# A product-key expert layer on one core: 640 gathers of expert rows replaced by one pass over the whole table on TensorE

## The chip, the cores and the metric

The kernel runs on one core of a Trainium2 chip (trn2), in one launch. The metric is the device time of that launch in microseconds, the median of three runs. Everything is float32.

## What is computed

Two layers of a streaming encoder, for 256 new frames of one stream (the prompt) and 64 next frames of another (the sample), 320 tokens of 1024 values. Each layer: norm, one input projection, three token mixers (recurrence, pooling, differential attention), each projected and gated, their sum through an output projection, residual; then norm and the experts, residual. The change lies in the merge and in the experts:

```python
g = sigmoid(gates).reshape(B, T, 3, 1024)
m = g[:, :, 0] * (ya @ proj_a) + g[:, :, 1] * (yb @ proj_b) + g[:, :, 2] * (yc @ proj_c)
x = x + m @ w_out
x = x + peer(rmsnorm(x, norm2_g), ...)

def peer(h, wq, subkeys, u, v):          # 8 heads, 128 x 128 = 16384 experts
    q = (hf @ wq).reshape(n, 8, 2, 128)
    s = einsum('nhpd,pkd->nhpk', q, subkeys)
    top_s, top_i = top_k(s, 16)
    cand = top_s[:, :, 0, :, None] + top_s[:, :, 1, None, :]     # 16 x 16
    best_s, best_c = top_k(cand, 16)
    i1, i2 = top_i[:, :, 0][best_c // 16], top_i[:, :, 1][best_c % 16]
    idx, gate = i1 * 128 + i2, softmax(best_s)
    act = gelu(einsum('nd,nhkd->nhk', x, u[idx]))
    return einsum('nhk,nhkd->nd', gate * act, v[idx])
```

So every token uses 8 x 16 = 128 of the 16384 experts of its layer; u and v hold 1024 values for each.

## The kernel before, in words

Tokens lie in three tiles: two of 128 prompt tokens, and the sample's 64, which stand twice (rows 64 to 127 repeat them) so that each copy takes half of the picks. The five engines each run a program written out by hand, and the sync engine (SP) and GpSimd (POOL) ask for the DMAs, in order, with a semaphore wait ahead of each.

A layer has two parts. The front: norm and transposes (`norm_turn`), six input blocks (`first_ff`, `ff`), recurrence and pooling, then eight heads (`head`), with the next head's q, k and v products (`qkv`) inside each. Then the merge and the experts. TensorE does the merge of tile 0 alone first (`gate`, `branches`, `merged_turn`, `first_output`, 256 columns at a time), its norm and its first queries, and starts the experts of tile 0. The merge of the other 192 tokens (`chunk`, `rest_output`) and their queries (`rest_queries`) are put between the experts' steps.

An expert step (`STEPS`, 80 a layer) is four picks: for one tile and head, 128 rows of 8 KB (u and v of one expert behind each other, one row for each token) are gathered by one indirect DMA each into one of 10 to 12 buffers (`UV`, cut from MIX_RINGS, WQKV_E and W). DVE takes the dot of the u half with the token (`dots`), ACT the GeLU, DVE multiplies the gate (`weigh`), ACT spreads the coefficient on a diagonal (DG), and TensorE adds the v half through that diagonal into PSUM (`experts`, as 64 x 64 quarters, four side by side). `gathers` on POOL waits for a buffer that TensorE has left (`uv_free`) and for the indices (`idx_ready`). The picks come from `route` on DVE: 24 units a layer (8 heads x 3 tiles), each in four parts that are put two units ahead of the steps that use them. PE's counts in the profile are twice those of the program: each float32 product is two records.

## Time and profile before

| | |
|---|---|
| three runs | 2523.05, 2525.89, 2527.15 us (median 2525.89) |
| span of the profiled execution | 2515.4 us |
| outside the span, against the median | 10.5 us |
| busy: PE, DVE, POOL, ACT | 76%, 63%, 31%, 27% |
| mean granted TensorE clock | 0.884 |
| DMA | 852.11 MB, 339 GB/s over the span |

The profiled execution has no time of its own beside its span; the median of the runs stands in for it. A busy PE is not PE at its peak, since matmuls overlap; what a product costs is read from a stretch without gaps, as its length over the count. The front of layer 0 lasts to about 250 us, that of layer 1 from about 1257 to 1496 us.

### The profile page before, as it was taken

Reading aid. Unit: us, or ns where it says so; the run is one execution under the profiler, and the core shown is the slowest. Engines: PE = TensorE matmul, PEld = TensorE weight load, DVE = VectorE, ACT = ScalarE, POOL = GpSimd, SP = SyncE. Lnnn points to the kernel's source line nnn. Section 1 sums busy time; section 2 is a strip of 40 time slices with the busy share of each in tenths; the row PEclk is TensorE's granted clock in tenths of the full one; section 3 lists DMA queues with packets and bytes.
Section 4 is the critical chain, followed back from the end, with each engine's and each line's share of the span. In section 5 each row is a group of like instructions: output and inputs, shape, how many; then the busy total and the mean of one; then the engine's idle time right before and its main releaser. Section 6 shows DMA issues by size and latency. Waiting matters only on the chain.

```text
span 2515.4 us, 31102 instructions
## 1 busy us (share of the span) xinstructions
PE 1900.7 (76%) x10724; PEld 1080.3 (43%) x10724; DVE 1588.1 (63%) x4316; ACT 677.1 (27%) x1675; POOL 778.0 (31%) x831
## 2 busy tenths in 40 slices
PE   7999988888787655555599999899777875555554
PEld 6556876654343211111165568866443441111111
DVE  3644156556767787888636531665666678788886
ACT  2423033332213222222333221333322222222223
POOL 0122022333433344444202110232344434444441
PEclk9999999998888778777799999999899988777777
DMA  6135849999999999999742357699999999999996
GB/s 217 66 119 178 317 191 417 417 412 419 419 420 404 415 416 415 413 416 418 317 155 73 131 191 285 254 417 417 409 419 420 419 410 412 420 415 412 413 411 263
DMA packets 156764, 852.11 MB, mean 339 GB/s; under 512 B 19312, under 2 KB 39280, under 8 KB 72640
## 3 DMA queue, kind: packets, MB, share of 16 engines
q0 software_dynamic: 95280, 677.24, 65.2%
q1 hardware_dynamic: 61328, 172.89, 18.8%
q8 instruction: 86, 1.41, 0.2%
q14 instruction: 70, 0.57, 0.1%
HBM read 843.35 MB, written 6.71 MB: 338 GB/s over the span
## 4 chain that ended last, share of the span: by engine, by line
DMA 33%; PE 25%; DVE 12%; issue 8%; PEld 7%; PEldq 6%; POOL 5%; ACT 3%; DVEq 2%; ACTq 0%; SPq 0%; POOLq 0%
DMA MIX_RINGS<-in_peer_uv_dram,IDX 15%; DMA W<-in_peer_uv_dram,IDX 10%; DMA WQKV_E<-in_peer_uv_dram,IDX 7%; PE ps L748 7%; PEldq L992 5%; PEld ps L816 4%; PE ps L1022 3%; POOL MIX_RINGS L697 3%; PE ps L766 3%; DVE MIX_RINGS L1595 2%; DVEq L1436 2%; PE ps L754 2%; DVE W L1595 1%; POOL W L697 1%; PE ps L776 1%
## 5 line engine op out<-in xcount | busy, mean ns | idle before, releaser
L990 PE MATMUL ps<-MIX_RINGS,GC 64*64 64x512 f32 x3200 | 664.4, 756 | 229.8 <-ACT GC L1219 218.3
L697 POOL DMA_INDIRECT MIX_RINGS<-in_peer_uv_dram,IDX x400 | 430.9, 1077 | 768.2 <-PEq L992 450.4
L990 PE MATMUL ps<-W,GC 64*64 64x512 f32 x1456 | 406.6, 751 | 267.3 <-ACT GC L1219 262.1
L990 PEld LDWEIGHTS ps<-MIX_RINGS,GC 64*64 64x64 f32 x3200 | 158.7, 162 | 535.7 <-issue 284.5
L697 POOL DMA_INDIRECT W<-in_peer_uv_dram,IDX x182 | 200.2, 1100 | 410.9 <-PEq L992 361.7
L1595 DVE CUSTOM_DVE_ANT_0 MIX_RINGS<-MIX_RINGS 128x1024 f32<-128x1024 f32 x224 | 269.0, 1223 | 81.7 <-DMA MIX_RINGS<-in_peer_uv_dram,IDX 75.8
L1595 DVE CUSTOM_DVE_ANT_0 MIX_RINGS<-MIX_RINGS,WQKV_E 128x1024 f32<-128x1024 f32 x176 | 213.2, 1225 | 161.1 <-DMA MIX_RINGS<-in_peer_uv_dram,IDX 155.1
L1219 ACT ACTIVATE GC<-twins,WV 128x64 f32<-128x64 f32 x640 | 170.3, 336 | 533.8 <-DVEq L1608 533.8
L990 PEld LDWEIGHTS ps<-W,GC 64*64 64x64 f32 x1456 | 95.8, 163 | 485.8 <-ACT GC L1219 284.0
L1213 ACT ACTIVATE GV<-AV 128x4 f32<-128x4 f32 x160 | 32.9, 205 | 749.4 <-DVEq L1596 749.3
L1595 DVE CUSTOM_DVE_ANT_0 W<-W,MIX_RINGS 128x1024 f32<-128x1024 f32 x126 | 154.0, 1225 | 40.1 <-DMA W<-in_peer_uv_dram,IDX 31.8
L816 PE MATMUL ps<-HT,W 128*128 128x192 f32 x768 | 147.4, 354 | 41.2 <-issue 31.6
L748 PE MATMUL ps<-WQKV_E,HT 128*128 128x384 f32 x512 | 171.5, 489 | 0.0
L816 PEld LDWEIGHTS ps<-HT,W 128*128 128x128 f32 x768 | 140.2, 210 | 48.3 <-issue 48.2
L644 POOL TENSOR_TENSOR rot_a<-MIX_RINGS,ROTT 128x128 f32<-128x128 f32 (+1 forms) x48 | 20.1, 436 | 378.8 <-ACT MIX_RINGS L1182 378.8
L990 PE MATMUL ps<-WQKV_E,GC 64*64 64x512 f32 x464 | 127.9, 674 | 10.2 <-ACT GC L1219 9.1
L748 PEld LDWEIGHTS ps<-WQKV_E,HT 128*128 128x128 f32 x512 | 95.0, 190 | 61.1
L879 PE MATMUL ps<-HT,W 128*128 128x256 f32 x512 | 114.3, 381 | 4.2 <-issue 4.2
L1595 DVE CUSTOM_DVE_ANT_0 W<-W,WQKV_E 128x1024 f32<-128x1024 f32 x56 | 68.5, 1226 | 64.2 <-DMA W<-in_peer_uv_dram,IDX 62.2
L879 PEld LDWEIGHTS ps<-HT,W 128*128 128x128 f32 x512 | 96.0, 190 | 30.3 <-issue 17.9
L697 POOL DMA_INDIRECT WQKV_E<-in_peer_uv_dram,IDX x58 | 60.3, 1039 | 120.7 <-PEq L992 105.7
L1213 ACT ACT_TABLE_LOAD x72 | 92.4, 1283 | 1.3
(276 smaller groups left out, 2789.6 us busy)
## 6 DMA issues: line engine op xcount, KB each, us to landing
W<-in_merge_w_dram SPq DMA_DIRECT2D x40, 1024.0 KB, 5.0
W<-in_merge_w_dram SPq DMA_DIRECT2D x60, 512.0 KB, 14.5
WQKV_E<-in_qkv_w_dram SPq DMA_DIRECT2D x16, 1536.0 KB, 7.4
W<-in_query_w_dram SPq DMA_DIRECT2D x16, 1024.0 KB, 11.7
W<-in_w_in_dram SPq DMA_DIRECT2D x12, 1024.0 KB, 11.6
W<-in_query_w_dram SPq DMA_DIRECT2D x20, 512.0 KB
W<-in_out_w_dram SPq DMA_DIRECT2D x8, 1024.0 KB, 13.7
MIX_RINGS<-in_peer_uv_dram,IDX POOLq DMA_INDIRECT x400, 14.8
```

The costliest lines, as they stand in the source:

```text
L697: pool.indirect_dma_start(UV[r], None, table, bass.IndirectOffsetOnAxis(IDX[:, n % 2, j:j + 1], 0))\
L748: i = pe.matmul(bank(n % 2, 0, 3 * HW), HT[:, c, t * P:(t + 1) * P], WQKV[par][:, c, :], start=c == 0, stop=c == KC - 1)
L754: i = pe.matmul(bank(n % 2, 0, 3 * HW)[k * CHUNK:(k + 1) * CHUNK], HT[:, c, SEQ:SEQ + DEC_SEQ], WQKV[k][:, c, :], start=c == 0, stop=c == ...
L766: i = pe.matmul(two(bank(b, 0, UNIT)), HT[:, c, 0:P], W2[b][:, :, c, :], start=c == 0, stop=c == KC - 1)
L816: m = pe.matmul(to, w[:, r, :], moving[:, r, P:TOK], start=n == 0, stop=n == len(rows) - 1)
L879: i = pe.matmul(bank(4 + 2 * slot, k * UNIT, (k + 1) * UNIT), W2[slot][:, k, c, :], HT[:, c, P:TOKD], start=c == 0, stop=c == KC - 1)
L990: pe.matmul(ps[o:o + CHUNK, n:n + 512], w[r, :], v[r, d * 512:(d + 1) * 512], start=False, stop=False, skip_group_check=True)
L992: pe.drain().then_inc(uv_free.sem, 2)
L1022: i = pe.matmul(bank(4 + n % 2, 0, TOK), W[:, FF_SLOT[u], c, k * P:(k + 1) * P], HT[:, c, 0:TOK], start=c == 0, stop=c == KC - 1)
L1213: act.activation(GV[:, :], AV[:, :], ACT.Gelu).then_inc(gv_ready.sem, 1)
L1219: act.activation(DG[:, p % N_DG, :], twins[:, 0:CHUNK], ACT.Copy, scale=WV[:, j:j + 1])\
L1595: dve.tensor_tensor_reduce(u, u, HN[t], 1.0, 0.0, ALU.mult, ALU.add, AV[:, j:j + 1])
```

## The change

The experts' tables come in another layout (`peer_uT`: u transposed in blocks of 128 experts; `peer_vR`: v in the same blocks, two blocks, a pair, to a load of 1 MB) and are read whole, once a layer, through five slots (`stream`). Nothing is gathered.

- *u half*: for each of 128 blocks, TensorE multiplies all 320 tokens (`activations`, 8 products of 320 columns), ACT takes the GeLU and POOL stores the rows in memory (`s_rows`), four blocks to a store.
- *Gates*: DVE routes a whole tile (`route`, `shares`, `picks`), TensorE turns the picks, and for each token DVE writes two one-hot matrices, 128 picks x 128 keys, the first scaled by the gate (`one_hot`). Their product on TensorE is the token's 128 x 128 gates (`gate_rows`, four tokens to a group, 80 groups a layer, placed after u blocks by `G_AT`). The prompt's go to memory (`g_rows`), the sample's stay (GR).
- *v half*: activations and gates are read back (SIN, GIN), DVE multiplies them (`coefficients`), and TensorE adds all blocks into PSUM (`values` for the two prompt tiles, 8 products of 512 columns a pair; `sample_values`, 4 of 512 columns with 64 output rows, the two blocks of a pair on the two halves).
- *Merge*: one pass for all 320 tokens (`gate`, `branches_ab`, `branch_c`, 40 products of 320 columns for each of 8 column blocks; `merge` on DVE), then `output` and the queries, all before the experts.
- The sample stands once; the small loads of the next layer are asked for in the middle of the v half.

```diff
@@ constants @@
-GROUP = 4
-PICKS_T = (TOPK, TOPK, TOPK // 2)
...
+BLOCKS = N_EXPERTS // P
+PAIRS = BLOCKS // 2
+STREAM = PH + 2 * PAIRS
+SLOT_USES = [FF_USES[i] + len(range(i, STREAM, SLOTS)) for i in range(SLOTS)]
+TOK4 = 4
+GROUPS_T = (P // TOK4, P // TOK4, DEC_SEQ // TOK4)
+GROUPS = sum(GROUPS_T)
+EXP_AT = (6, 47, 88)
+TURN_AT = (12, 52, 92)
+G_AT = (14, 54, 94)
+SPILL = 16
+SPILLS = SEQ // SPILL
+S_CHUNK = 4
+S_CHUNKS = BLOCKS // S_CHUNK
+S_IN = 4
+G_CHUNK = 16
+G_CHUNKS = BLOCKS // G_CHUNK
+LAST = 4
@@ sync @@
-                def chunk_weights(c):
...
+        for m in range(PAIRS):
+            stream(l, PH + m, peer_uT[l, m])
+        for m in range(PAIRS):
+            if m % (G_CHUNK // 2) == 0:
+                j = m // (G_CHUNK // 2)
+                if j == 0:
+                    for i in range(2):
+                        sp.wait_ge(*g_out[i].at(l, SPILLS // 2))
+                elif j == 1:
+                    sp.wait_ge(*pk_ready.at(l, TILES))
+                else:
+                    sp.wait_ge(*c_ready.at(l, (j - 1) * G_CHUNK // 2))
+                sp.dma_start(GIN[j % 2], g_rows[:, :, j * G_CHUNK * SPILL:(j + 1) * G_CHUNK * SPILL]
+                             .rearrange("g p x -> p g x")).then_inc(g_in[j % 2].sem, 16)
+            if m % (S_CHUNK // 2) == 0:
+                c = m // (S_CHUNK // 2)
+                if c < S_IN:
+                    sp.wait_ge(*g_ps.at(l, GROUPS))
+                else:
+                    n = PH + PAIRS + m - (S_IN - 1) * S_CHUNK // 2 - 1
+                    sp.wait_ge(*w_used[n % SLOTS].at(l, nth(n) + 1))
+                sp.wait_ge(*s_out[c % 2].at(l, c // 2 + 1))
+                sp.dma_start(SIN[:, c % S_IN].rearrange("p b t -> p (b t)"), s_rows[c]).then_inc(s_in[c % S_IN].sem, 16)
+            stream(l, PH + PAIRS + m, peer_vR[l, m])
+            if m == PAIRS // 2 and l + 1 < DEPTH:
+                small(l + 1)
@@ gpsimd @@
-            def gathers(l, n):
...
+    def store_g(l, gi):
+        pool.wait_ge(*g_ev.at(l, (gi + 1) * SPILL // TOK4))
+        pool.dma_start(g_rows[gi], GST[:, gi % 2].rearrange("p i t -> p (i t)")).then_inc(g_out[gi % 2].sem, 16)
+    def store_s(l, c):
+        pool.wait_ge(*u_ev.at(l, (c + 1) * S_CHUNK))
+        pool.dma_start(s_rows[c], SST[:, c % 2].rearrange("p b t -> p (b t)")).then_inc(s_out[c % 2].sem, 16)
@@ tensor @@
-            def chunk(l, c, parts=(0, 1)):
...
-            def experts(l, s):
...
+    def gate(l, dc, b):
+        if dc:
+            pe.wait_ge(*sgm_ev.at(l, (dc - 1) * N_BRANCH + b + 1))
+        pe.wait_ge(*mw_in[dc % 2].at(l, dc // 2 + 1))
+        for c in range(KC):
+            i = pe.matmul(bank(b, 0, TOK), MW[dc % 2][:, b, c, :], HT[:, c, :], start=c == 0, stop=c == KC - 1)
+        i.then_inc(gate_ps.sem, 1)
+    def branches_ab(l, dc):
+        if dc:
+            pe.wait_ge(*merged.at(l, dc))
+        for b in range(2):
+            for c in range(RC):
+                pe.matmul(bank(3 + b, 0, TOK), MW[dc % 2][:, 3, b * RC + c, :], YT[:, b * RC + c, :],
+                          start=c == 0, stop=c == RC - 1)
+    def activations(l, b):
+        m, k = divmod(b, 2)
+        n = PH + m
+        if k == 0:
+            pe.wait_ge(*w_in_slot[n % SLOTS].at(l, nth(n) + 1))
+        if b >= 2:
+            pe.wait_ge(*u_ev.at(l, b - 1))
+        for c in range(KC):
+            i = pe.matmul(bank(b % 2, 0, TOK), W2[n % SLOTS][:, k, c, :], HT[:, c, :],
+                          start=c == 0, stop=c == KC - 1)
+        i.then_inc((u_ps, w_used[n % SLOTS])[k].sem, 1)
+    def gate_rows(l, t, k):
+        j = number(t, k)
+        pe.wait_ge(*oh_ready.at(l, j + 1))
+        if j >= 2:
+            pe.wait_ge(*g_ev.at(l, j - 1))
+        for x in range(TOK4):
+            i = pe.matmul(bank(2 + j % 2, x * P, (x + 1) * P), OH[:, j % 2, x, 1, :], OH[:, j % 2, x, 0, :],
+                          start=True, stop=True)
+        i.then_inc(g_ps.sem, 1)
+    def values(l, t, m, tell):
+        n = PH + PAIRS + m
+        c, at = divmod(m, S_CHUNK // 2)
+        for b in range(2):
+            for half in range(2):
+                i = pe.matmul(bank(2 + 2 * t + half), SIN[:, c % S_IN, 2 * at + b, cols_of(t)],
+                              VW[n % SLOTS][:, b, half * 512:(half + 1) * 512],
+                              start=m == 0 and b == 0, stop=m == PAIRS - 1 and b == 1, skip_group_check=True)
+        if tell:
+            i.then_inc(v_ps.sem, 1)
+    def sample_values(l, m):
+        n = PH + PAIRS + m
+        c, at = divmod(m, S_CHUNK // 2)
+        for half in range(2):
+            for b in range(2):
+                i = pe.matmul(bank(6 + half)[b * DEC_SEQ:(b + 1) * DEC_SEQ], SIN[:, c % S_IN, 2 * at + b, SAMPLE],
+                              VW[n % SLOTS][:, b, half * 512:(half + 1) * 512],
+                              start=m == 0, stop=m == PAIRS - 1, skip_group_check=True)
+        i.then_inc(w_used[n % SLOTS].sem, 1)
...
+        for b in range(BLOCKS):
+            activations(l, b)
+            for t in range(TILES):
+                if b == TURN_AT[t]:
+                    picks_turn(l, t)
+            for t, k in groups_at(b):
+                gate_rows(l, t, k)
+        pe.wait_ge(*g_ev.at(l, GROUPS))
+        pe.wait_ge(*pk_ev.at(l, TILES))
+        for m in range(PAIRS - LAST):
+            arrived(l, m)
+            for t in range(2):
+                values(l, t, m, False)
+            sample_values(l, m)
+        for t in range(2):
+            for m in range(PAIRS - LAST, PAIRS):
+                if t == 0:
+                    arrived(l, m)
+                values(l, t, m, m == PAIRS - 1)
+        for m in range(PAIRS - LAST, PAIRS):
+            sample_values(l, m)
+        if l + 1 < DEPTH:
+            norm_turn(l + 1, 0, [0, 1])
+            first_ff(l + 1, slice(0, SEQ))
+            norm_turn(l + 1, 0, [2])
@@ vector @@
-            def dots(l, t, s):
-            def weigh(l, t, g, s):
...
+    def one_hot(l, t, k):
+        j = number(t, k)
+        if k == 0:
+            dve.wait_ge(*pk_ev.at(l, t + 1))
+        if j >= 2:
+            dve.wait_ge(*g_ps.at(l, j - 1))
+        for x in range(TOK4):
+            at = k * TOK4 + x
+            key1, key2, share = (PKT[:, t % 2, i, at:at + 1] for i in range(3))
+            dve.tensor_scalar(OH[:, j % 2, x, 0, :], iota[:, :], key1, share, ALU.is_equal, ALU.mult)
+            dve.tensor_scalar(OH[:, j % 2, x, 1, :], iota[:, :], key2, None, ALU.is_equal)
+        dve.drain().then_inc(oh_ready.sem, 1)
+    def coefficients(l, m):
+        c, at = divmod(m, S_CHUNK // 2)
+        j, i = divmod(m, G_CHUNK // 2)
+        if at == 0:
+            dve.wait_ge(*s_in[c % S_IN].at(l, c // S_IN + 1))
+        if i == 0:
+            dve.wait_ge(*g_in[j % 2].at(l, j // 2 + 1))
+        s = SIN[:, c % S_IN, 2 * at:2 * at + 2]
+        own = s[:, :, 0:SEQ].rearrange("p b (g t) -> p b g t", g=SPILLS)
+        g = GIN[j % 2].rearrange("p g (i t) -> p i g t", i=G_CHUNK)[:, 2 * i:2 * i + 2]
+        dve.tensor_tensor(own, own, g, ALU.mult)
+        dve.tensor_tensor(s[:, :, SAMPLE], s[:, :, SAMPLE], GR[:, 2 * m:2 * m + 2, :], ALU.mult)
+        dve.drain().then_inc(c_ready.sem, 1)
...
+        for q in range(PH):
+            for part in range(4):
+                route(l, 0, q, part)
+        shares(l, 0)
+        picks(l, 0)
+        for q in range(PH):
+            for part in range(4):
+                route(l, 1, q, part)
+                one_hot(l, 0, 4 * q + part)
+        shares(l, 1)
+        picks(l, 1)
+        for q in range(PH // 2):
+            for part in range(4):
+                route(l, 2, q, part)
+                for k in range(2):
+                    one_hot(l, 1, 8 * q + 2 * part + k)
+        shares(l, 2)
+        picks(l, 2)
+        for k in range(GROUPS_T[2]):
+            one_hot(l, 2, k)
+        for m in range(PAIRS):
+            coefficients(l, m)
```

On TensorE, where tile 0's queries end and the experts begin. The names are tiles; L816 is the merge of the other tokens, L858 and L869 queries and key scores, L990 the experts. Before:

```order
L858 MATMUL ps<-HT,MIX_RINGS 128x128 x16
L816 MATMUL ps<-HT,W 128x192 x16
L816 MATMUL ps<-YT_SALL,W 128x192 x8
L869 MATMUL ps<-SKT,QS 128x128 x2
L816 MATMUL ps<-HT,W 128x192 x8
L816 MATMUL ps<-YT_SALL,W 128x192 x8
L990 MATMUL ps<-MIX_RINGS,GC 64x512 x16
L858 MATMUL ps<-HT,W 128x128 x8
L816 MATMUL ps<-HT,W 128x192 x16
L816 MATMUL ps<-YT_SALL,W 128x192 x8
L990 MATMUL ps<-WQKV_E,GC 64x512 x2
L990 MATMUL ps<-MIX_RINGS,GC 64x512 x2
```

Between two steps of the experts (16 products each) stand queries of tile 0 and the merge of the other tokens. The changed kernel at the same place (its own line numbers): L763 and L777 are the last head's queries and the key scores, L793 the u products, L804 the turn of tile 0's picks, L817 the gate products.

```order
L763 MATMUL ps<-HT,M 128x320 x16
L777 MATMUL ps<-SKT,QS 128x128 x2
L779 MATMUL ps<-SKT,QS 64x128
L793 MATMUL ps<-HT,M 128x320 x104
L804 MATMUL ps<-ident,PK 128x128 x3
L793 MATMUL ps<-HT,M 128x320 x16
L817 MATMUL ps<-M 128x128 x4
L793 MATMUL ps<-HT,M 128x320 x8
L817 MATMUL ps<-M 128x128 x4
```

No merge products stand between the experts' any more, and a group of four gate products follows each u block from the fifteenth on, until its tile is done.

On DVE, inside the experts of tile 0. Before (L1595 the dots with their waits for gathered rows, L1603 the gate, L1506 to L1512 the next route):

```order
L1603 TENSOR_TENSOR WV<-GV,GATE 128x4 [waits gv_ready]
L1595 ISA MIX_RINGS,AV<-MIX_RINGS,WQKV_E 128x1024 [waits uv_in6]
L1595 ISA MIX_RINGS,AV<-MIX_RINGS,WQKV_E 128x1024 [waits uv_in7]
L1595 ISA W,AV<-W,WQKV_E 128x1024 [waits uv_in8]
L1595 ISA W,AV<-W,WQKV_E 128x1024 [waits uv_in9]
L1506 COPY WQKV_E<-WQKV_E 128x256 [waits sc_ev]
L1509 MAX MX<-WQKV_E 128x8 x2
```

Each dot waits for its own gathered rows, and the route stands behind them. The changed kernel (L1462 and L1463 a token's two one-hot matrices, L1391 to L1402 two quarters of a route):

```order
L1391 MAX MX<-M 128x8 x2
L1394 MAX_INDEX GC<-MX,M 128x8 x2
L1395 TENSOR_TENSOR M<-MX 128x256
L1462 TENSOR_SCALAR M<-iota,M 128x128 [waits g_ps]
L1463 TENSOR_SCALAR M<-iota,M 128x128
L1399 MAX BS<-M 128x8
L1401 MATCH_REPLACE M<-BS,M 128x256
L1402 MAX_INDEX BC<-BS,M 128x8
```

A quarter of a route now stands ahead of each group's eight one-hot rows (one token's two are shown), which wait for the gate products of two groups before; no DVE instruction of this stage waits for a load.

## Rows read from the trace of the kernel before

**Rows 1.** The page's forty slices: busy tenths, granted clock, DMA and its rate.

```profile
PE   7999988888787655555599999899777875555554
...
PEclk9999999998888778777799999999899988777777
DMA  6135849999999999999742357699999999999996
GB/s 217 66 119 178 317 191 417 417 412 419 419 420 404 415 416 415 413 416 418 317 155 73 131 191 285 254 417 417 409 419 420 419 410 412 420 415 412 413 411 263
```

**Rows 2.** Stages: stretch, length, then PE, PEld, DVE, ACT, POOL busy, PEclk, DMA share, GB/s.

```profile
250.00:323.00 73.00, 73.00 (x343) 64.18 (x343) 8.99 (x23) 7.67 (x21) 0.00 (x0) 1.00 0.76 274
360.00:1240.00 880.00, 601.33 (x3650) 289.90 (x3648) 635.36 (x1698) 228.35 (x570) 336.60 (x312) 0.84 1.01 416
```

**Rows 3.** Groups by line: busy us, mean ns | idle before them, and its releasers.

```profile
L697 POOL DMA_INDIRECT MIX_RINGS<-in_peer_uv_dram,IDX x400 | 430.9, 1077 | 768.2 <-PEq L992 450.4 <-DVEq L1576 227.7 <-issue 90.1
...
L697 POOL DMA_INDIRECT W<-in_peer_uv_dram,IDX x182 | 200.2, 1100 | 410.9 <-PEq L992 361.7 <-issue 33.1 <-PE ps L816 16.1
```

**Rows 4.** DMA queues of the page: packets, MB, share of 16 engines.

```profile
q0 software_dynamic: 95280, 677.24, 65.2%
```

**Rows 5.** The chain in order of time: start us, us, engine, line and records.

```profile
24.90 3.79 PE ps L1002 x32
29.35 34.45 PE ps L1022 x128
...
79.15 10.32 PE ps L748 x32
89.47 5.31 PE ps L754 x32
...
249.75 3.72 PE ps L776 x16
...
256.93 10.36 PE ps L766 x48
...
330.23 3.85 PE ps L858 x32
...
1274.72 34.66 PE ps L1022 x128
...
1495.72 5.96 PE ps L776 x16
```

**Rows 6.** Timeline of PE: start us, us from first start to last end, records.

```profile
699.52 1.95 PE L990 MATMUL ps<-MIX_RINGS,GC 64*64 64x512 f32 x16 [2.49 <-ACT GC L1219]
...
715.24 1.15 PE L888 MATMUL ps<-SKT,QS 128*128 128x128 f32 x8
...
1265.31 1.09 PE L730 MATMUL ps<-ident,MIX_RINGS 128*128 128x128 f32 x8 [1.85 <-DVE MIX_RINGS L1444]
```

**Rows 7.** Groups of DVE by line and form, as Rows 3.

```profile
L1524 DVE FIND_INDEX8 IX<-MX,WQKV_E 128x8 uint32<-128x128 f32 x96 | 26.2, 285 | 0.0
...
L1521 DVE MAX8 MX<-WQKV_E 128x8 f32<-128x128 f32 x96 | 23.5, 285 | 4.5
...
L1525 DVE TENSOR_TENSOR WQKV_E<-MX 128x256 f32<-128x256 f32 x48 | 19.6, 408 | 0.0
...
L1481 DVE TENSOR_SCALAR MIX_RINGS<-MIX_RINGS,rec 128x128 f32<-128x128 f32 x16 | 4.5, 280 | 0.0
```

**Rows 8.** DMAs of tile W asked for by SP in the first 40 us.

```profile
DMA to landing us min/median/max: 7.5/10.7/13.2
```

**Rows 9.** Timeline of the end: DVE's last adds to the residual stream.

```profile
2504.87 1.22 DVE L1671 TENSOR_TENSOR X<-X,ps 128x1024 f32<-128x1024 f32 x1 [0.86 <-ACT YT_SALL L1355]
2506.18 2.53 DVE L1673 TENSOR_TENSOR X<-X,YT_SALL 128x1024 f32<-128x1024 f32 x2
```

More of the change, by code:

```diff
@@ L865, in first_scores @@
[L865 to L876 removed]
+                    i.then_inc(out_ps.sem, 1)
@@ L881, in rest_queries, with key_scores @@
-                i.then_inc(w_used[slot].sem, 1)
-            def rest_scores(l, h):
-                pe.wait_ge(*pq_ev.at(l, PH + h + 1))
+                        i = pe.matmul(bank((6, 0)[h % 2] + k)[:, cols], W2[h % SLOTS][:, k, c, :], HT[:, c, cols],
+                                      start=c == 0, stop=c == KC - 1, skip_group_check=True)
+                    if cols.stop == TOK:
+                        i.then_inc((pq_ps, w_used[h % SLOTS])[k].sem, 1)
+            def key_scores(l, h):
+                pe.wait_ge(*pq_ev.at(l, h + 1))
+                if h:
+                    pe.wait_ge(*sc_ev.at(l, h))
+                half = slice(h // 4 * DEC_SEQ, (h // 4 + 1) * DEC_SEQ)
@@ L1145, in _ @@
-                pe.drain().then_inc(layer_done.sem, 1)
+                branch_c(l, 0)
+                for dc in range(1, KC):
+                    for b in range(N_BRANCH):
+                        gate(l, dc, b)
+                    branches_ab(l, dc)
+                    branch_c(l, dc)
+                pe.wait_ge(*outw_in.at(l, KC // 2))
+                pe.wait_ge(*merged.at(l, KC - 1))
+                output(l, 0, range(KC - 1))
+                pe.wait_ge(*merged.at(l, KC))
+                pe.wait_ge(*sgm_ev.at(l, KC * N_BRANCH))
@@ new lines, in _ @@
+                output(l, 0, range(KC - 1, KC))
+                output(l, 1, range(KC - 2))
+                norm_turn(l, 1, [0])
+                output(l, 1, range(KC - 2, KC))
+                output(l, 2, range(KC - 2))
+                norm_turn(l, 1, [1])
+                output(l, 2, range(KC - 2, KC))
+                pe.wait_ge(*nt_ev.at(l, (TILES + 2) * TURNS))
+                queries(l, 0, slice(0, SEQ))
+                norm_turn(l, 1, [2])
+                pe.wait_ge(*nt_ev.at(l, 2 * TILES * TURNS))
@@ new lines, in _ @@
+                act.activation(LE[:, 0:1], eps_c[:, :], ACT.Sqrt)
+                for t in range(TILES):
+                    act.wait_ge(*x_ready.at(l, t + 1))
+                    squares([t])
+                    if t < 2:
+                        turned(l, 1, [t])
+                turned(l, 1, [2])
+                queries(0)
+                for h in range(1, PH):
+                    queries(h)
+                    key_scores(h - 1)
+                key_scores(PH - 1)
+                for b in range(BLOCKS):
+                    activations(b)
+                    for t in range(TILES):
+                        if b == EXP_AT[t]:
+                            exponents(t)
+                        if b == TURN_AT[t]:
+                            picks_turn(t)
+                    for t, k in groups_at(b):
+                        gate_rows(t, k)
@@ L1897, in constants @@
     lam = [0.8 - 0.6 * np.exp(-0.3 * l) for l in range(DEPTH)]
-    lc = np.array([[x, 1.0 - x, l * N_EXPERTS] for l, x in enumerate(lam)], np.float32)
+    lc = np.array([[x, 1.0 - x] for x in lam], np.float32)
     return {"rot_table": rot, "pool_inv": pool_inv, "layer_consts": lc}
```

1113 lines of the change are left out of this document (373 added, 740 removed).

## The prediction

> **What bounds the kernel now.** I read the slices first [rows 1]: from the ninth slice to the twentieth, and again from the twenty-seventh to the end, the DMA engines are at 9 tenths and 404 to 420 GB/s, while PE falls to 5 or 6 tenths and its granted clock to 7 or 8. The stage table says it in one line [rows 2]: from 360 to 1240 us DMA share 1.01 at 416 GB/s, PE busy 601 of 880 us at clock 0.84. So the expert stage of a layer waits for its gathers: 640 of them ([rows 3]: 400 + 182, and 58 more in a third group), 128 rows of 8 KB each, 671 of the 677 MB of the software queue [rows 4], 1610 us at 416 GB/s. The rest, some 250 us of front and 110 us of merge, queries and first routes in each layer, is TensorE at full clock: from 250 to 323 us PE is busy without a gap at 1.00 [rows 2]. Two limits, therefore: bytes in the expert stage, TensorE columns outside it.
>
> **What the change puts in their place.** The gathers go; the table is read once a layer. That is 2 x 67 = 134 MB a layer, plus 21 MB of activations and 17 MB of gates, each written and read back: 210 MB, 505 us at 416 GB/s. But every expert is now multiplied with every token, so the stage's work moves onto TensorE, in float32. So a column's price decides, and I take it from unbroken stretches of the chain, where PE waits for nothing and the clock is 1.00 [rows 5]. Two records are one product (the page counts twice what the order lists); the length of the stretch over the number of products is the spacing that a stream pays, while the mean duration of one record includes overlap and isn't used:
> - 320 columns: 128 records in 34.45 us, 64 products, 0.538 each.
> - 384 columns: 16 products in 10.32, 0.645. 256: 24 in 10.36, 0.432. 128: 16 in 3.85, 0.241.
> - 384 columns onto half the output rows, two such in alternation on the two column halves: 16 in 5.31, 0.332.
> - 512 columns on the whole array: not in the trace. From 256 to 384 the price grows by 0.213, one more such step gives 0.858; in proportion to 384, 0.860. I take 0.858. Its half-array form: 0.332 x 512/384 = 0.442 paired; unpaired it would be 0.858.
>
> Step by step, for one layer:
> 1. *Front up to the third branch.* The third branch's first product starts at 249.75 us [rows 5]. Two gates are 320 instead of 256 columns wide (16 x 0.106 = 1.7) and 8 products of the first two branches stand before the transposes (8 x 0.538 = 4.3): 255.8. Gate 0 stands in a wait for the softmax, free now and then.
> 2. *Merge.* 8 + 7 x 40 = 288 products of 320 columns, 154.9, and 0.2 between column blocks: 156.4. Its weights, 2.6 MB per 21.5 us, and 4 MB of output weights land in time.
> 3. *Output, queries, key scores.* 48 products of 512 columns 41.2; 24 transposes at 0.136 [rows 6] 3.3; queries 16 x 0.432 + 3.8 (64 columns, as the 3.79 of [rows 5]) + 7 x 16 x 0.538 = 71.0; 48 score products x 0.241 = 11.6; waits for norms and evictions that nothing covers, 5. Together 132.
> 4. *First half of the table (u).* 128 blocks x 8 x 0.538 = 551. Between them 80 groups of 4 products of 128 columns: 0.96 by spacing, 1.15 by the whole row [rows 6]; I take 1.06, near the middle: 85. Turns of picks 1. Together 637. The cover: while PE takes 4.30 + 0.96 = 5.3 us for a block and a group, DVE has 8 one-hot rows, 8 x 0.280, and a quarter of a route, 4 x 0.285 + 0.408 [rows 7], 3.8 with 0.3 of fences to come: it stays ahead, so routing costs nothing in this stage. picks(t) is about 12 wide operations of up to 2048 elements, some 14 us, inside gaps of 30 us that EXP_AT, TURN_AT and G_AT leave. Queued behind PE's wait for a group is the next u block; it is reached 5.3 us after the last, DVE 4.1.
> 5. *Second half (v).* A pair of blocks: 8 x 0.858 + 4 x 0.442 = 8.63; 64 pairs 552, 1 for the start. DMA per pair 1.05 MB of v, 0.33 of activations, 0.26 of gates = 1.64 MB in 8.63 us, 190 GB/s of 416: hidden, and SP asks 5 pairs (v) or 7 (activations) ahead, 43 us or more against landings of 7.5 to 13.2 [rows 8]. If that cover were gone, PE would wait for each pair's products with DVE's (c_ready) as the releaser; that is rival E. At the first pair SP's queue stands before the waits for stored gates and for the last group; v's first loads are behind them. The last group is at block 109 and SP, which has just asked for the last u pair, comes there at about block 118: met, with 10 blocks left for the first loads.
> 6. *Into the next layer.* The first u weights of the new layer lie in slot 0, which the last v pair uses: the load starts at the end of v. Such loads land in 7.5 us at the least [rows 8]; then 16 x 0.432, a transpose and its eviction 1.6, 3.8, small transposes 1.7: 21 us to the 320-column products. From those to the third branch it is 1495.72 - 1274.72 = 221 [rows 5], plus the 6.0 of step 1: 248.
> 7. *End.* Eviction 1.0, two adds 2.4, square, root, scale and store: 9.5, as now (from 2504.87 to the end it is 10.5, [rows 9]).
>
> Sum: 255.8 + 248 + 2 x (156.4 + 132 + 637 + 553) + 9.5 = 3470. The profiled execution now has a span of 2515.4 and, outside it, 10.5 to the median of 2525.89; I keep these 10.5: **3481 us**, 955 more than before, 38% slower. u and v alone are 2208 us against the 1610 of gathers, and the gathers also hid the merge and the queries of 192 tokens (in the order of before they stand between the rows of the expert products), which now stand alone.
>
> A rule that speaks against my prices: the Trainium skill, "TensorE: Matmul & The Clock Gate", section "Back-to-back issue gap", gives 81 ns per matmul at 128 columns and 131 at 512 for streams of weight loads and matmuls, and "FP8 and Floating Point Precision" says true FP32 takes 4 passes. By that a 512-column product would cost 0.524, one of 320 (between the two) 0.42, and the whole about 2690 us. The rows go against it at every width they have: 0.645 at 384 [rows 5], where the rule would give 0.46.
>
> **Rivals.**
> A. *The clock doesn't hold.* The longest gapless stretch at 1.00 is 73 us [rows 2]; now there would be 1100 us of it. If TensorE got the 0.884 that it has on average now (mean over the execution), the 2954 us of steps 2 to 5 (without starts) grow by 0.131 of themselves, 388: 3869. For it: nothing like this load is in the trace. Against it: the clock falls here only where PE waits (0.84 at 601 of 880 us). The same page's note on a peak-current limit of 13/16 names three busy cores of a die as the trigger and says that one or two never trip it; one runs here, and no row can show it. 4%.
> B. *DVE sets the pace of the u half.* The two-scalar compare-and-multiply isn't in the trace. If it and the plain compare each cost twice the 0.280 row, a step is 6.3 instead of 5.3: 32 steps (only tile 0 carries a quarter of a route per step) in 2 layers, +64: 3545. It decides from a step of 5.3 on, 40% above the rows. 8%.
> C. *The half-array products of v don't pair*, because here both alternate within one half of v and not over c: 4 x 0.416 x 64 x 2 = +213: 3694. Against it: same form, same alternation as the 0.332 row. 4%.
> D. *Not slower: whole-array products overlap much more in long streams.* A quarter-array row shows that it can be: 8 products of 512 columns in 1.95 us [rows 6], 0.24 each, four side by side. If whole-array ones ran two side by side, the 2740 us of products of 256 and more columns in steps 2 to 5 would be 1370 or somewhat more, since weights must be loaded too: about 2150. It decides from a factor of 0.65 on (955 of the 2740 gone), a 320-column product at 0.35 instead of 0.538. Against it: the four lie on different quarters, and five widths on the whole array show one slope. 2%. The page's rule above (2690, still slower): 1%.
> E. *Stalls that I don't see*, the round trip of activations and gates through memory above all (SP stands in order: one late gate load blocks v behind it; 1 KB pieces): up to 1 us a pair, +128: 3610. 8%.
>
> **Numbers.** Forecast 73%. Its own spread is small: group price 0.96 to 1.15 (-16 to +14), waits and starts -15 to +40. Range 3440 to 3600, with B inside and most of E. Measurement tells 0.2%, some 5 us. Faster 1.5%, same 0.5% (both D's, most of it at a full overlap), slower 98%.
>
> **What would show it.** PE at 9 tenths and its clock at 9 or 10 in nearly every slice; DMA at 4 to 5 tenths; the chain over 80% PE; u products 0.538 apart, v's 0.858; per layer u 637 and v 552 us. Wrong: PE idle before the group products with DVE as releaser (B), v pairs above 8.7 us with PE busy (C) or with idle before them (E), a clock row under 9 where PE is full (A), spacing under 0.5 (D).

## The result, and the profile after

The changed kernel takes 3484.2 us (median of 4 runs, 3481.7 to 3487.1) where the kernel before takes 2525.9: 1.381 times as long by the ratio worked out over the runs, 95% interval 1.379 to 1.383 (the two medians alone give 1.379). The forecast was 3481, in a range of 3440 to 3600.

Three lines of the page of the changed kernel answer to [rows 1], then its queues and the chain of waits by engine and by line:

```profile
PE   8999999999999999999999999999999999999998
...
PEclk9999999999999999999999999999999999999999
DMA  4233313555544645554233432235555455455542
...
q1 hardware_dynamic: 114400, 459.95, 38.8%
q0 software_dynamic: 16944, 81.61, 5.7%
...
PE 98%; ACT 1%; DVE 0%; DMA 0%; issue 0%; DVEq 0%; SPq 0%; ACTq 0%
PE ps L793 32%; PE ps L828 26%; PE ps L841 7%; PE ps L725 6%; PE ps L706 5%; PE ps L763 4%; PE ps L817 4%; PE ps L962 2%; PE ps L749 2%; PE ps L740 2%; PE ps L734 2%; PE ps L712 1%; PE ps L942 1%; PE ps L777 1%; PE ps L886 0%; PE ps L779 0%
```

The bound has changed sides. DMA went from 9 tenths to 4 to 6, the software queue from 677 MB [rows 4] to 82, and TensorE has no slice under 8 tenths, at 9 tenths of its clock or more in every one (0.996 on average). In the chain the u products (L793) hold 32%, v's whole-array products (L828) 26% and its half-array ones (L841) 7%.

The stages of the first layer, in the columns of [rows 2]: merge; output, queries and scores; the u half; the v half; and the way into the next layer.

```profile
256.00:415.00 159.00, 158.34 (x584) 111.36 (x584) 14.98 (x21) 12.37 (x27) 0.00 (x0) 0.99 0.36 139
415.00:549.00 134.00, 131.25 (x506) 81.89 (x504) 45.09 (x179) 20.23 (x40) 0.00 (x0) 1.00 0.25 91
549.00:1173.00 624.00, 624.00 (x2698) 461.68 (x2699) 268.66 (x1027) 114.38 (x222) 25.00 (x47) 1.00 0.52 173
1173.00:1745.00 572.00, 571.31 (x1544) 221.39 (x1542) 58.76 (x124) 6.39 (x12) 0.53 (x1) 1.00 0.48 172
1745.00:1990.00 245.00, 234.69 (x1067) 148.34 (x1067) 113.75 (x341) 79.08 (x206) 40.45 (x86) 0.98 0.35 121
```

PE is busy for 624.00 of 624 us in the u half and for 571.31 of 572 in the v half. The expert stage of before had 601 of 880 at clock 0.84. It was shorter than u and v together (880 against 1196 us), and it held the merge and queries of 192 of the 320 tokens besides.

What a product costs stands in the chain of the changed kernel (start, length, line, records; two records are one product), and what a pair of v blocks costs in TensorE's timeline:

```profile
1095.38 77.52 PE ps L793 x288
...
1708.60 27.66 PE ps L828 x64
```

```profile
1181.57 7.13 PE L828 MATMUL ps<-M 128*128 128x512 f32 x16
1188.63 1.94 PE L841 MATMUL ps<-M 128*64 128x512 f32 x8
1190.50 1.98 PE L828 MATMUL ps<-M 128*128 128x512 f32 x4
```

A u product is 77.52 / 144 = 0.538 us. A whole-array v product is 27.66 / 32 = 0.864. A pair lasts from 1181.57 to 1190.50, 8.93 us.

### The profile page after: what moved, and what is told of

Read it like the earlier page. It is cut to its first block, busy times and chain, and to the rows that moved or that the text cites. A ratio compares the mean times of both kernels' runs of the same rounds, so it can differ in the third digit from the quotient of the medians.

```text
span 3485.3 us, 32734 instructions
## 1 busy us (share of the span) xinstructions
PE 3439.2 (99%) x12774; PEld 2049.8 (59%) x12774; DVE 1006.3 (29%) x3388; ACT 467.4 (13%) x1011; POOL 136.3 (4%) x283
## 4 chain that ended last, share of the span: by engine, by line
PE 98%; ACT 1%; DVE 0%; DMA 0%; issue 0%; DVEq 0%; SPq 0%; ACTq 0%
PE ps L793 32%; PE ps L828 26%; PE ps L841 7%; PE ps L725 6%; PE ps L706 5%; PE ps L763 4%; PE ps L817 4%; PE ps L962 2%; PE ps L749 2%; PE ps L740 2%; PE ps L734 2%; PE ps L712 1%; PE ps L942 1%; PE ps L777 1%; PE ps L886 0%; PE ps L779 0%
## 5 line engine op out<-in xcount | busy, mean ns | idle before, releaser
L793 PE MATMUL ps<-HT,M 128*128 128x320 f32 x4096 | 1130.5, 432 | 2.2 <-ACT M L1222 2.2
L793 PEld LDWEIGHTS ps<-HT,M 128*128 128x128 f32 x4096 | 765.4, 190 | 300.2 <-ACT M L1222 2.6
L828 PE MATMUL ps<-M 128*128 128x512 f32 x2048 | 911.3, 598 | 0.0
L828 PEld LDWEIGHTS ps<-M 128*128 128x128 f32 x2048 | 379.2, 190 | 529.2 <-issue 528.8
L1462 DVE TENSOR_SCALAR M<-iota,M 128x128 f32<-128x128 f32 x640 | 220.8, 345 | 470.0 <-PE ps L817 359.4
L841 PE MATMUL ps<-M 128*64 128x512 f32 x1024 | 246.6, 604 | 0.0
L1232 ACT ACTIVATE M<-ps 128x320 f32<-128x320 f32 x256 | 111.9, 437 | 937.7 <-PE ps L793 937.7
L725 PE MATMUL ps<-HT,M 128*128 128x320 f32 x768 | 212.5, 436 | 0.0
L725 PEld LDWEIGHTS ps<-HT,M 128*128 128x128 f32 x768 | 147.0, 192 | 61.8 <-issue 2.0
L817 PEld LDWEIGHTS ps<-M 128*128 128x128 f32 x1280 | 168.0, 192 | 25.3
L1463 DVE TENSOR_SCALAR M<-iota,M 128x128 f32<-128x128 f32 x640 | 179.0, 280 | 0.0
L706 PE MATMUL ps<-M,HT 128*128 128x384 f32 x512 | 171.5, 489 | 0.0
L817 PE MATMUL ps<-M 128*128 128x128 f32 x1280 | 168.7, 275 | 0.0
L841 PEld LDWEIGHTS ps<-M 128*64 128x64 f32 x1024 | 62.6, 136 | 169.1 <-issue 169.1
L763 PE MATMUL ps<-HT,M 128*128 128x320 f32 (+2 forms) x576 | 145.8, 412 | 1.0 <-ACT HT L1100 1.0
L763 PEld LDWEIGHTS ps<-HT,M 128*128 128x128 f32 x576 | 103.1, 190 | 39.8 <-issue 3.7
## 6 DMA issues: line engine op xcount, KB each, us to landing
M<-g_rows SPq DMA_DIRECT2D x16, 2048.0 KB, 10.5
```

Of the source, the lines that this page charges most:

```text
L706: i = pe.matmul(bank(n % 2, 0, 3 * HW), HT[:, c, t * P:(t + 1) * P], WQKV[par][:, c, :], start=c == 0, stop=c == KC - 1)
L725: i = pe.matmul(bank(b, 0, TOK), MW[dc % 2][:, b, c, :], HT[:, c, :], start=c == 0, stop=c == KC - 1)
L763: i = pe.matmul(bank((6, 0)[h % 2] + k)[:, cols], W2[h % SLOTS][:, k, c, :], HT[:, c, cols], start=c == 0, stop=c == KC - 1, skip_group_ch ...
L793: i = pe.matmul(bank(b % 2, 0, TOK), W2[n % SLOTS][:, k, c, :], HT[:, c, :], start=c == 0, stop=c == KC - 1)
L817: i = pe.matmul(bank(2 + j % 2, x * P, (x + 1) * P), OH[:, j % 2, x, 1, :], OH[:, j % 2, x, 0, :], start=True, stop=True)
L828: i = pe.matmul(bank(2 + 2 * t + half), SIN[:, c % S_IN, 2 * at + b, cols_of(t)], VW[n % SLOTS][:, b, half * 512:(half + 1) * 512], start= ...
```

## The experiments

Each changes the kernel before or the changed kernel in one respect. The kernel before took 2523.3 us beside the first four; 2519.7 beside the second writing of the one-hot rows, the grouped v products, the half rows and bfloat16; and 2519.0 beside the third writing and the unpaired products. The changed kernel wasn't run again beside them. Differences are taken to its 3484.2, so one of a few us means little by itself: the kernel before alone moved by 7 (2519.0 to 2525.9).

**Seven eighths of the u products left out.**

```diff
-                for c in range(KC):
+                for c in range(1):
```

> The changed kernel, but with one of the eight products of each u block (seven eighths of the contraction over the model width are left out). Theory: in the u half nothing but TensorE counts, and VectorE's routing runs in its cover with little room. Taking 7 x 128 products of 0.538 us a layer away, 482 us, uncovers it: a block and a group would take PE 0.54 + 0.9 = 1.4 us, while VectorE needs 3.9 us for eight one-hot rows and a quarter of a route, so the u half (624 us in the trace of the changed kernel) falls not to 142 but to VectorE's own busy time there, 269 us, plus fences and the first selection of picks: about 330 a layer, and the whole to about 2900 us, with PE idle before the group products and VectorE as releaser. Rival 1 (TensorE alone bounds, whatever is taken from it): 3484 - 964 = 2520 us. Rival 2 (the store and reload of activations and gates, not VectorE, comes next): u half of about the DMA share of 108 MB at 416 GB/s, 260 us, with DMA as releaser, about 2760.

Measured: 2904.8 us in one execution, so 579 of the 964 us taken away were gained. In its trace waits in and around the u half (total, times, longest), then the stages u and v:

```profile
PE ps L817 <- DVEq L1464: 81.2, 73, 2.5
...
ACT M L1232 <- DMA s_rows<-M: 34.2, 9, 7.1
...
PE ps L793 <- ACT M L1232: 28.5, 10, 6.4
```

```profile
549.00:885.00 336.00, 199.46 (x909) 132.50 (x910) 265.32 (x1018) 110.60 (x222) 25.70 (x48) 0.85 0.89 321
885.00:1457.00 572.00, 569.42 (x1545) 220.91 (x1543) 61.38 (x128) 7.11 (x13) 0.00 (x0) 1.00 0.48 173
```

The gate products (L817) now wait for VectorE's one-hot rows in 73 of 80 groups. The u half is 336 us with VectorE busy for 265 of them, and v stays at 572. VectorE is the next bound of the u half, 288 us below TensorE. DMA, at a share of 0.89 here, isn't far behind it: ScalarE's evictions (L1232), for which PE waits 28.5 us, wait themselves for the stores of activations.

**The merge of 192 tokens cut out of the kernel before.**

```diff
-                    for n, r in enumerate(rows):
+                    for r in rows[:1]:
```

> The kernel before, with one product instead of the whole contraction in the merge product of the 192 tokens whose merge stood between the rows of the expert products (most of that contraction is left out; its weights are still loaded). Theory: this work lies beside the gathers, which bound the expert stage (DMA share 1.01 at 416 GB/s), and costs nothing: 2526, within 10 us. Rival (the chain of waits puts some 4% of the span, about 108 us, on the weight loads of this line, so they are on the path): down to about 2430. If the theory holds, the change pays these products twice: once because they are wider now, and once because they lost their cover.

Measured: 2523.9 us beside 2523.3, ratio 1.0001 (0.9988 to 1.0014). From 360 to 1240 us of its trace:

```profile
360.00:1240.00 880.00, 543.52 (x3196) 219.99 (x3196) 635.66 (x1697) 226.39 (x566) 333.70 (x311) 0.82 1.01 415
```

PE lost 58 us of work in the stage and the stage didn't move: DMA share 1.01 as before. The 4% that the chain of the kernel before gives to these weight loads was no cost. When they went, the chain gave most of that share to the gathers (DMA from 33 to 36%). The merge of these 192 tokens was free there.

**The same cut in the changed kernel**, 6 of 40 products left in a column block, in three loops like this one:

```diff
-                for c in range(KC):
+                for c in range(1):
```

> The changed kernel, with one product for each of the three sources and two halves in a column block of the merge, 6 instead of 40 (most of the contraction is left out; all weights are still loaded). Theory: the merge stands on TensorE's path alone, so each product costs its 0.538 us until the load of the merge weights, 2.6 MB per column block at 416 GB/s = 6.3 us and 2 layers of 8 blocks, comes out instead: at most 34 x 8 x 2 x 0.538 = 293 us go, at least 200 us, 3190 to 3285. Rival (the merge was hidden in part by other waits): less than 150 us go.

Measured: 3279.1 us, 205 less (ratio to before 1.299, 1.297 to 1.301). Most of the merge's product time now stands on the path. The 205 are for all 320 tokens, and the merge of tile 0 stood alone before too; what was hidden before were the products of 192 tokens, some 58 us of TensorE's work a layer. Not all of the 293 came back: the merge weights come next. They account for 47 of the missing 88 us. In the shortened merge (256 to 315 us) the granted clock is also only 0.76, where it was 0.99; the record doesn't break down the rest. From TensorE's waits:

```profile
PE ps L725 <- DMA M<-in_merge_w_dram: 47.0, 10, 11.8
```

**Twice the table's bytes.** Each load is followed by a copy of the same megabyte to an array that nothing reads.

```diff
+                    sp.dma_start(spare_rows[len(again)], src).then_inc(extra.sem, 16)
```

> The changed kernel with each load of the expert table (1.05 MB, 256 of them) followed by a copy of the same 1.05 MB within memory, which nothing waits for but the end: 268 MB more to read and to write. Theory: the expert stages take 173 GB/s of the 416 that the gathers had, so bytes are no bound; with the copies it is about 173 + 215 = 390 GB/s of reads in the v half (near the limit) and the time stays within 1% of 3484. Rival E of the prediction (the round trip of activations and gates is close to pacing the v half): the copies lengthen every landing and PE waits at each pair, +50 us or more. If bytes written count as much as bytes read, 600 GB/s would be wanted, and the time would grow by some 30%; that would show a limit, and not that it was near before.

Measured: 3483.5 us, within 1 us of the changed kernel (ratios 1.3799 and 1.3806). The u and v halves in its trace:

```profile
549.00:1173.00 624.00, 623.98 (x2698) 461.71 (x2699) 266.94 (x1024) 114.41 (x221) 25.01 (x47) 1.00 0.80 278
1173.00:1745.00 572.00, 571.41 (x1545) 221.41 (x1543) 60.45 (x128) 6.36 (x12) 0.53 (x1) 1.00 0.75 283
```

DMA shares of 0.52 and 0.48 became 0.80 and 0.75, and neither half grew. So rival E falls with room to spare. My expectation of 390 GB/s was a slip: the copies of a half are 67 MB, and 67 MB in 572 us are 117 GB/s, not 215; 172 became 283.

**One-hot rows written twice, and three times.** The loop over the four tokens of a group runs again, the same values to the same place, with a fence between. The edit for three times:

```diff
-                for x in range(TOK4):
+                for x in range(3 * TOK4):
+                    if x in (TOK4, 2 * TOK4):
+                        fence()
+                    x %= TOK4
```

> The changed kernel with every one-hot row written a second time (8 more rows of 345 or 280 ns per group of four tokens, plus a fence). It tells how far VectorE is from pacing the u half. By the trace of the changed kernel a group costs VectorE 4 x 0.345 + 4 x 0.280 = 2.5 us, and with a quarter of a route 4.1 (the period in the kernel with an eighth of the u products, where VectorE paced: 4.15), against 5.2 for a block and a group on TensorE. Theory (rival B's mechanism with its threshold at 5.2): the step becomes about 6.7 in the 32 groups of tile 0 that carry a route, 1.5 more each, and about 5.2 to 5.9 in tile 1; 50 to 75 us a layer, the whole 3585 to 3635. If VectorE were still far away: 3484. If the writes disturbed TensorE's reads (contention, whatever the pace): growth in all 80 groups, more than 200 us.

Measured: 3494.3 us (ratio 1.3864, 1.3841 to 1.3887), only 10 more. The expectation failed, and VectorE's timeline of this run says where:

```profile
642.21 0.34 DVE L1465 TENSOR_SCALAR M<-iota,M 128x128 f32<-128x128 f32 x1
642.48 0.28 DVE L1466 TENSOR_SCALAR M<-iota,M 128x128 f32<-128x128 f32 x1
642.67 0.34 DVE L1465 TENSOR_SCALAR M<-iota,M 128x128 f32<-128x128 f32 x1
...
647.99 0.34 DVE L1465 TENSOR_SCALAR M<-iota,M 128x128 f32<-128x128 f32 x1
```

I had added durations, 0.345 + 0.280 = 0.625 for a pair of rows. The records overlap: a pair starts 0.46 us after the last (642.21, 642.67). A doubled step is therefore 5.8 us here and not 6.7, and VectorE's lead covers the first 16 steps of tile 0 (from 612.04 to 690.21 us, still 5.21 apart). From there to the last, at 778.14, TensorE's groups come 5.50 apart on average, 16 x 0.3 = 5 us a layer: the 10 measured. It is the mistake that the prediction avoided for TensorE, by taking spacings, and made for VectorE. The third writing, expected from spacings:

> The changed kernel with every one-hot row written three times. With the rows written twice the trace has VectorE at 5.5 to 5.8 us a step where a route runs beside, and PE follows only after it has used up VectorE's lead. Theory (threshold of rival B, now from spacings: 8 rows take 1.87 us, fence included, and not the 2.5 of their durations added up): a step with a route takes 7.4, 2.2 over the 5.2 of TensorE, 32 of them a layer less a lead of some 8 us make 62; the 48 others take 5.75 and add 0.5 each, of which gaps between tiles give back some: 62 + 15 a layer, 3484 + 150 = about 3635. Rival (there is a lead or slack of another kind, as the small effect of the second writing, +10, suggests): under 3540.

Measured: 3732.1 us in one execution, +248 and not +150. TensorE's timeline in a part with routes, and its waits over the execution:

```profile
694.34 1.16 PE L817 MATMUL ps<-M 128*128 128x128 f32 x8 [1.57 <-DVEq L1467]
...
702.09 1.72 PE L817 MATMUL ps<-M 128*128 128x128 f32 x8 [2.29 <-DVEq L1467]
...
709.65 1.16 PE L817 MATMUL ps<-M 128*128 128x128 f32 x8 [0.42 <-DVEq L1467]
```

```profile
PE ps L817 <- DVEq L1467: 173.9, 137, 2.6
```

In tile 0, 32 groups start from 614.10 to 843.40: 7.40 apart, as expected (7.4). In tile 1 they start from 883.48 to 1089.04: 6.63 apart, where I had 5.75. Tile 1 carries quarters of routes too, those of the sample's tile, in every second step; and a set of eight rows with its fence is 2.0 us, not 1.87. The sample's 16 groups start from 1129.13 to 1217.00, 5.86 apart. With 31 x 2.20 + 31 x 1.43 + 15 x 0.66 a layer gains 122, two 245, of the 248 measured. So VectorE paces the u half from 5.2 us a step on. What a step with a quarter of a route takes in the changed kernel itself, its own VectorE timeline shows (first row, last row, and the next step's first):

```profile
641.05 0.39 DVE L1462 TENSOR_SCALAR M<-iota,M 128x128 f32<-128x128 f32 x1 [2.18 <-PE ps L817]
...
644.49 0.29 DVE L1387 FIND_INDEX8 GC<-MX,M 128x8 uint32<-128x128 f32 x1
646.25 0.35 DVE L1462 TENSOR_SCALAR M<-iota,M 128x128 f32<-128x128 f32 x1 [1.48 <-PE ps L817]
```

It works for 3.7 us and stands idle for 1.48 before the next step, which begins 5.20 after the first.

**The half-array products of two v pairs issued together.**

```diff
-                    sample_values(l, m)
+                    if m % 2:
+                        sample_values(l, m - 1)
+                        sample_values(l, m)
```

> The changed kernel with the half-array products (those of the sample's tokens) of two v pairs issued together, 8 after every second pair instead of 4 after each; same products, same operands. The trace of the changed kernel has a v pair at 8.93 us where whole-array products at 0.864 and half-array ones at 0.442 make 8.68. Theory 1: the 0.25 us are spent at the switch between the two kinds, once a pair; with half of the switches 32 x 0.25 x 2 layers = 16 us go: 3468. Theory 2: each half-array product costs 0.50 and not 0.44, or the pair's first product waits for its weights: nothing changes, 3484 within 5 us.

Measured: 3463.0 us (ratio 1.3739, 1.3719 to 1.3758), 21 less. The chain in its v half:

```profile
1190.50 13.93 PE ps L828 x32
1204.43 3.58 PE ps L841 x16
1208.02 13.93 PE ps L828 x32
```

The same in the changed kernel:

```profile
1181.64 7.06 PE ps L828 x16
1188.70 1.87 PE ps L841 x8
```

Two pairs take 17.52 us, 8.76 each; they were 8.93. Half of the switches gone saves 0.17 a pair, so one round of the switch, to the other shape and back, costs about 0.35 us. The lengths of the stretches say the same. Eight more whole-array products add 13.93 - 7.06 = 6.87 us, 0.859 each, which leaves 0.19 of the 7.06 for the change of shape; 32 in a row would then be 27.68, and 27.66 were measured. Four more half-array ones add 1.71, 0.43 each, which leaves 0.16. Theory 1 holds; my 0.25 was too small because the 0.864 and 0.442 set against it held a part of the switch themselves. The Trainium skill says as much in "TensorEngine Tiling (Array Packing)", section "Key Properties": a change of the tiling mode drains TensorE. The trace agrees so far that each change costs time, 0.19 and 0.16 us; a drain as such is in no row.

**Both blocks' half-array products on one column half.**

```diff
-                        i = pe.matmul(bank(6 + half)[b * DEC_SEQ:(b + 1) * DEC_SEQ], SIN[...]
+                        i = pe.matmul(bank(6 + half)[0:DEC_SEQ], SIN[...]
```

> The changed kernel with both blocks' half-array products of a v pair on the same column half (the second block's sum for the sample's tokens goes to the rows of the first). It tells whether these products ran two side by side, rival C's question. Theory: they did, at 0.442 each; on one half they take turns at 0.86, 4 x 0.42 a pair, 128 pairs, +213 to 3697. Rival: the 0.442 is what a half-array product of 512 columns costs by itself: no change, 3484.

Measured: 3701.7 us in one execution, +218. Its chain:

```profile
1189.77 7.07 PE ps L828 x16
1196.83 3.58 PE ps L841 x8
```

Four half-array products take 3.58 us instead of 1.87 (1188.70 to 1190.57 in the chain of the changed kernel). Four at the whole-array price of 0.859, with 0.16 for the change, would be 3.60. In the changed kernel they do run two side by side, and rival C is answered by taking the pairing away.

**Half the bytes of a gathered row, in the kernel before.** A row is 4 KB; both products read it.

```diff
-                    pool.indirect_dma_start(UV[r], None, table, ...)
+                    pool.indirect_dma_start(UV[r][:, 0:D_MODEL], None, table.rearrange('n (two d) -> (n two) d', two=2), ...)
```

> The kernel before, with each gathered row 4 KB instead of 8 KB: only the u half of a row is fetched and both products read it (the v half of the table is left out); the count of gathers, rows and products is the same. Theory: bytes bound the expert stage; its 1610 us of gathers become 805 and the next bound is VectorE, 635 of 880 us a stage in the trace of before, so a stage is some 660 us: 2526 - 2 x 220 = about 2090. Rival: the gathers are bound by their number (640 of 128 rows, 2.5 us each) or by their descriptors: no change, 2526.

Measured: 2257.8 us in one execution, 262 less. The stage of its trace that answers to the second of [rows 2], and its chain by engine:

```profile
360.00:1100.00 740.00, 565.19 (x3632) 281.36 (x3634) 618.50 (x1682) 228.13 (x563) 339.23 (x308) 0.89 0.77 267
...
DVE 35%; PE 31%; issue 10%; PEld 9%; DVEq 5%; DMA 4%; ACT 3%; PEldq 2%; POOL 1%; ACTq 0%; SPq 0%; POOLq 0%
```

Bytes bounded the kernel before: the share of DMA in the chain falls from 33% to 4%. The number of gathers didn't bound it, since that is unchanged: the software queue has 95280 packets in both, with 342 MB here and 677 before. (An index now counts half rows, so the rows fetched aren't those of the picks; their number and size are as said.) The size was off: I had let VectorE work without a gap, and it is busy for 618 of 740 us. What fills its other 122 us the record doesn't break down.

**The expert stage in bfloat16.** GpSimd's queue loads the table with a cast, and SP takes over the stores. The u and v products, one-hot rows, gates and stored activations are bfloat16. Of a longer edit:

```diff
-                    i = pe.matmul(bank(b % 2, 0, TOK), W2[n % SLOTS][:, k, c, :], HT[:, c, :],
+                    i = pe.matmul(bank(b % 2, 0, TOK), UWB[n % SLOTS][:, k, c, :], HTB[:, c, :],
...
+                pool.wait_ge(*w_used[n % SLOTS].at(l, nth(n)))
+                pool.dma_start(WB[n % SLOTS], src).then_inc(cast_in[n % SLOTS].sem, 16)
```

> The changed kernel with its expert stage in bfloat16: the table is loaded by GpSimd's queue with a cast from float32 (same bytes read, half written), u and v products, the one-hot rows, the gates and the stored activations are bfloat16; sums stay float32. In bfloat16 a 64-column half-array or 512-column product isn't in any trace here. Theory: a float32 product of N columns costs N x 4 / 2.4 ns + about 5 by the traces (512: 0.864, 320: 0.538), a one-pass product a quarter, 0.216 and 0.135. Then the u half is 128 x 8 x 0.135 + 80 x 0.25 = 160 us on TensorE and VectorE paces it at 4.15 a step, about 330; the v half is 64 x (8 x 0.216 + 4 x 0.11) = 140 us on TensorE and bound by 67 + 10 + 8 MB at 416 GB/s = 205 us, or by the VectorE products, 64 x 1.0. The two layers lose 2 x (624 + 572 - 330 - 205) = 1320: about 2170 us, below both kernels. Rival 1: the casting queue moves less than 416 GB/s (half: 2500). Rival 2: the clock granted falls because TensorE waits at every block (0.85 in the kernel with an eighth of the u products); it only matters outside the bound stages, +50.

Measured: 2142.3 us (2137.9 to 2143.0), ratio to before 0.8495 (0.848 to 0.851): faster than both. Its u and v stretches, and TensorE in one u block and one v pair where it doesn't wait for data:

```profile
549.00:885.00 336.00, 213.58 (x1478) 127.86 (x1478) 250.00 (x1045) 115.26 (x224) 39.06 (x74) 0.91 0.85 184
885.00:1080.00 195.00, 139.92 (x648) 49.22 (x659) 35.14 (x106) 7.00 (x12) 25.84 (x49) 0.88 0.98 222
```

```profile
642.24 0.40 PE L841 MATMUL ps<-M 128*128 128x128 bf16 x4 [2.05 <-DVEq L1490]
642.47 1.25 PE L817 MATMUL ps<-M 128*128 128x320 bf16 x8
...
881.06 1.90 PE L852 MATMUL ps<-M 128*128 128x512 bf16 x8
882.89 0.62 PE L865 MATMUL ps<-M 128*64 128x512 bf16 x4
883.44 1.90 PE L852 MATMUL ps<-M 128*128 128x512 bf16 x8
```

One product is one record here. A v product is (882.89 - 881.06) / 8 = 0.23 us instead of 0.864; eight u products are done in 1.25 us instead of 4.30. The granted clock is 1.00 from 881 to 883 us. TensorE now waits, in u for VectorE's rows (2.05 us before a group). In v it waits for VectorE's products (L1530), which wait for the stored activations (L1528), and for loads of v, at a DMA share of 0.98. Over the execution:

```profile
DVE M L1528 <- DMA M<-s_rows: 253.6, 14, 39.1
...
PE ps L852 <- DVEq L1530: 106.8, 9, 15.7
...
PE ps L852 <- DMA M<-in_peer_vR_dram: 22.5, 37, 2.0
```

The v half ends at 1074 us, 217 us after its first product at 857, where 205 were expected, and u takes 309 where it was 330. With the price of float32 on TensorE gone from the expert stage, the same plan (whole table, every expert with every token) beats the float32 gathers by 15%. The kernel with gathers wasn't run in bfloat16, so this shows what float32 cost the plan, and not which plan is the better one in bfloat16. On the four passes of true FP32 ("FP8 and Floating Point Precision", section "TensorE Precision Notes") the Trainium skill and these rows agree in the ratio: 0.864 / 0.23 is 3.8. The 131 ns that its "TensorE: Matmul & The Clock Gate", section "Back-to-back issue gap", gives for 512 columns in a stream is in neither kernel; bfloat16 shows 230 here.

## Why the prediction was right

Term by term, from the starts in the trace of the changed kernel (first layer; the second differs by 1 us):

| step | predicted, us | measured, us |
|---|---|---|
| 1, up to the third branch | 255.8 | 258.0 |
| 2, merge | 156.4 | 156.8 |
| 3, output, queries, scores | 132 | 134.1 |
| 4, u half | 637 | 623.8 |
| 5, v half | 553 | 570.5 |
| 6, into the next layer | 248 | 246.7 |
| 7, end | 9.5 | 9.0 |

**The bound before** (bytes) is confirmed by the half rows, and **the lost cover** by the pair of merge cuts: 0 us in the one kernel, 205 in the other.

**Column prices** (steps 2 to 5) were right because each was the length of an unbroken stretch over its products. The 512-column price, carried over from 256 to 384 columns, was 0.858 for a measured 0.864 (0.859 without the switch). One reading beside them was wrong: "five widths on the whole array show one slope" holds for 128 columns and more only. 64 columns cost as much as 128 (3.79 and 3.85 us for 16 products [rows 5]); no forecast term hung on it.

**Step 4 was 13 us a layer too long.** The term that was mis-sized is the group of gate products, 1.06 for the four. A block and a group come every 5.20 us in the trace and the block is 4.30, so a group costs 0.90: less than the spacing of the row that I had (0.96), and 80 x 0.16 = 13. I had gone halfway towards the length of the whole row, though the stretch behind it overlaps.

**Step 5 was 17 us a layer too short.** A pair was to take 8.63 us and takes 8.93: 8 x 0.859 + 4 x 0.43 = 8.58, and 0.35 for a round of switching between whole-array and half-array products. No step had the switch as a term, and the grouping of two pairs showed it. Over both layers step 4 is 26 us too long and step 5 is 35 too short, so they largely cancel, which is luck and not accuracy.

**The 10.5 us outside the span** weren't there. The profiled execution of the changed kernel took 3487.1 us for a span of 3485.3, 1.8 outside. Other profiled executions here have 1.8 outside too (2257.8 and 2256.0 with half rows), so the 10.5 were mostly the distance between one execution and the median of others. The spans therefore compare as 3485 to 3470: 15 short, not 3. That the forecast of 3481 lies 3 us from the median is luck to that extent too; the 15 are 0.4%, and what the prediction got right is the mechanism, and the two long steps to 2 and 3%.

**Step 4's cover** held: VectorE's step with a route is 3.7 us (4.1 predicted), and TensorE's wait for one-hot rows isn't among the rows of its waits. **Rival B** had the right mechanism and threshold, as the third writing shows; but it said that only tile 0 carries quarters of routes, and tile 1 does in every second step. **Rival A**: the clock is 1.00 through both halves, 1196 us of unbroken work. **C**, **D** and **E** fall with the unpaired run, the 0.864 and the doubled loads; with the 0.864 falls also the rule by which the whole would have taken 2690 us. The sign that the prediction gave for C, a v pair above 8.7 us with PE busy, did show (8.93), but for the switch and not for a missing pairing.

## What to carry over

Before bytes are traded for arithmetic, price the arithmetic by the spacing of products in an unbroken stretch, in the same data type; 420 MB instead of 671 are worth little if every expert then meets every token at 0.864 us per 512 float32 columns. Then ask what the stalls of the old bound were hiding: the merge cost nothing between gathers and its full length afterwards. Read spacing, not duration, on VectorE too, and make an added load large enough to use up its engine's lead.

## What the runs showed of the hardware

- A round of switching between float32 products on the whole array and pairs on half of it costs about 0.35 us of TensorE's time (8.93 to 8.76 us a pair with half the switches).
- Small VectorE operations of one kind in a row overlap: 0.345 and 0.280 us long, 0.23 us apart on average.
- TensorE held the full clock through 1196 us of gapless float32 products; the granted clock was lower in stages where it waited often: 0.84 in the expert stage of before, 0.85 in u with an eighth of its products, 0.91 and 0.88 in u and v in bfloat16. With one-hot rows written three times, where it waited before most groups, it was 0.95 in tile 0 and 0.97 in tile 1.
- A casting load brought 1 MB of float32 in as half as much bfloat16, and the v half in bfloat16 ran at a DMA share of 0.98 with 222 GB/s shown, where the gathers of before showed 416 at 1.01. The rate shown counts the bytes after the cast: that page has 422 MB read and 44 written, 466 together, but 333 moved, and the 133 missing are half of the table's 268. In the changed kernel, without a cast, 459 read and 82 written stand beside 544 moved.
